# The root of the mean square in the key weights' table, a new order on the vector engines, and hand-placed buffers moved by 32 bytes

## The chip, the cores and the metric

The kernel runs on all 8 NeuronCores of one Trainium2 chip, as one program with other data on each core. Its time is the device time in microseconds of the slowest core. The engines of a core are TensorE (PE), VectorE (DVE), ScalarE (ACT), GpSimd (POOL) and SyncE (SP); POOL and SP issue nearly all DMAs.

## The reference

One step of a one-layer hybrid encoder. A prompt of 1024 frames and 16 meta tokens, and 32 new frames of a running stream, pass through a normalisation, one input projection, two branches (retention and "FoX" forgetting attention), gates, an output projection and an MLP:

```python
xn = rmsnorm(h, norm1_g)                       # h * rsqrt(mean(h*h) + EPS) * g
z = jnp.einsum('btd,de->bte', xn, w_in)        # rq, rk, rv, rg, fq, fk, fv, ff, ga, gb
rk = rotary(rk, pos) * RET_QK_DIM ** -0.5      # retention: 4 heads, keys of 128, values of 256
new_state = exp(lg * c_len) * state + einsum('bhmd,bhmv->bhdv', kf * exp(lg * (c_len - 1.0 - n)), vf)
s = q k^T * FOX_DIM ** -0.5 + cq - ck          # FoX: 8 heads of 128, softmax, then p @ v
m = sigmoid(ga) * (ret_o @ w_ret_out) + sigmoid(gb) * (fox_o @ w_fox_out)
h = h + m @ w_o;  h = h + relu(rmsnorm(h, norm2_g) @ w_ff1) ** 2 @ w_ff2
```

All is float32, and the outputs are the new frames, the retention states and the FoX keys, values and gates.

## The kernel before, in words

Each core owns 128 prompt frames and 4 of the 32 sample frames. Keys and values are needed of all frames, so every core projects all of them: seven blocks of 128 frames of the other cores (blocks 0 to 6), one block of the 16 meta tokens and 32 sample frames ("few", block 7), and its own block ("own", block 8). A product in float32 is made of three in the rounded format fp32r: an operand is split into a high part (written by ACT, a copy or scaled copy into fp32r) and a low part (written by DVE, the operand less its high part), and `three` multiplies low by high (L766), high by low (L767) and high by high (L768). In each the activations are the stationary operand and the weights, 512 columns, the moving one.

The root of the mean square is not applied to the activations ahead of the projection; it is known late, from the rows of x (`x_rows`, squared by ACT with a running sum, L1181), and scales results.

The stages that the change touches, in PE's order:

- `rk`, blocks 0 to 8: retention keys. `x_first` (blocks 0 to 3) arrives in eight pieces with the weights' pieces. `x_rest` (4, 5, then 6), `x_few` and `x_own` follow on SP's queue. ACT's `x_high(c)` and DVE's `x_low(c)` split them (L1173, L1477). DVE's `key_rows(b)` rotates a block's keys out of the PSUM banks into `k_weighted_rows` (L1508 to L1520).
- `kx(0)`: the prior state of the retention is not built from values of the other frames. Instead PE forms x^T times weighted keys, half of x's columns at a time, over blocks 0 to 7: `x_again` rows (x, loaded once more by POOL, 512 columns) are the stationary operand, the weighted key rows the moving one. ACT's `key_weights(b)` writes the high part of the keys times a table `kprior` (decay per row and head, L1192, L1194 for the few rows), DVE's `key_rows_low(b)` the low part (L1545). ACT's `x_again_high(i)` and DVE's `x_again_low(i)` split the rows of x (L1228, L1556), and the square of the root is their scale in the kernel before.
- the query strips `rq` for few and own, `kx(1)` for the other half of the columns, then `rv` and the state, the FoX keys (`FOX_ROWS`, 18 strips), the FoX values (344 columns), the attention and the dense rest.

The order of each engine's work is written out by hand: every engine's block is a list of instructions with semaphore waits, so an instruction that waits holds up all that stands behind it on its engine. POOL's list begins with five small fills, waits for the first piece of `x_rest`, loads `x_rows` 0 to 8 through a ring of four buffers (a load waits for the square of the block four before), waits for all nine squares, then loads `x_again` 0 to 15 through a ring of six. ACT's list is all four `x_high`, then squares with `key_weights` between them, the square root, then the `x_again` splits. DVE's `x_roots` finishes the root with small steps (L1459 to L1536) once all nine squares are there. SP's list is the early loads, the constants, `x_then_h_T` (the frames of this core, transposed, to which the output is added near the end), and the weights unit by unit.

In the FoX key loop ACT squares each strip's heads (L1289), takes a square root (L1161, once DVE has sent the mean) and copies the turned rows of the strip before (`fox_turned`, L1273) out of a PSUM bank; PE's state products at L901 wait for that bank for the first strips.

SBUF holds first the named buffers (`sb`), then a region in which `place(kib, ...)` puts buffers by hand at an offset in KiB. That region begins where the small tiles end. `under` puts a buffer in the place of one that comes later.

Of the kernel before, what the change touches and what calls it, by code (L numbers as in the profile page):

```python
# [183 lines left out]
def layer(nc, x_tok, x_few, x_own, x_mine_T, x_first, x_rest, state_ret, cache_kT, cache_v, cache_logf, norm1_gT, b_forget, q_norm_gT, k_norm_g,  # L184
# [30 lines left out]
    for i in range(SPLIT_SLOTS):  # L215
        if i == 2:
            kxr_hi = under("k_weighted_rows_hi", ctx, [P, NB - 1, RH * P], F32R)
        if i == 3:
            with ExitStack() as s:
                xs_hi = s.enter_context(nc.sbuf_tensor("x_rows_again_hi", [P, AGAIN, 512], F32R))  # L220
                xs_more, xs_more_lo = (under(n, ctx, [P, 512], d) for n, d in (("x_rows_again4", F32), ("x_rows_again_lo4", F32R)))
                s.enter_context(nc.sbuf_tensor("to_x_rows_again5", [P, 512], F32))
                xs_last, xs_last_lo = (under(n, ctx, [P, 512], d) for n, d in (("x_rows_again5", F32), ("x_rows_again_lo5", F32R)))
# [73 lines left out]
    xs = [place(56 + 2 * i, f"x_rows_again{i}", [P, 512]) for i in range(4)] + [xs_more, xs_last]  # L297
    xs_lo = [place(56 + 2 * i, f"x_rows_again_lo{i}", [P, 512], F32R) for i in range(4)] + [xs_more_lo, xs_last_lo]
# [75 lines left out]
    prior_in = sem("prior_weights_landed")  # L374
    dec_in = sem("decays_landed")
# [20 lines left out]
    r_ok = sem("x_root_ready")  # L396
    root_v = sem("mean_square_ready")
# [90 lines left out]

    def x_again_root(i, m):

        b = i % (NB - 1)
        return rtx[0:m, 2, b:b + 1] if b < OTHERS else x_root(B_FEW, m)
# [91 lines left out]
    with ctx, nc.Block() as block:  # L584

        @block.sync
        def _(sp):
# [58 lines left out]
        CONSTS = 16 * 9  # L646

        @block.gpsimd
        def _(pool):
# [9 lines left out]
            pool.wait_ge(xT_in[0], 16)  # L659
            for b in range(NB):  # L660
# [4 lines left out]
                pool.dma_start(xr[b % 4][0:m, :], x_tok[c0:c1, :]).then_inc(x_in[b % 4], 16)  # L665

            pool.wait_ge(x_sq, NB)
            for i in range(2 * (NB - 1)):
                half, b = divmod(i, NB - 1)
                m = again_rows(b)  # L670
                c0 = block_cols(b)[0]
                c1 = c0 + m
                if i >= AGAIN:
                    pool.wait_ge(kx_used, i - AGAIN + 1)
                pool.dma_start(xs[i % AGAIN][0:m, :], x_tok[c0:c1, 512 * half:512 * half + 512]).then_inc(xs_in[i % AGAIN], 16)
# [473 lines left out]
        def _(act):  # L1149
# [67 lines left out]
            act.wait_ge(r_ok, 1)  # L1217


# [5 lines left out]
            def x_again_high(i):  # L1225
                m = again_rows(i % (NB - 1))
                act.wait_ge(xs_in[i % AGAIN], 16 * (i // AGAIN + 1))
                ins = nc.scalar.activation(xs_hi[0:m, i % AGAIN, :], xs[i % AGAIN][0:m, :], ACT.Copy, scale=x_again_root(i, m))  # L1228
                if m == NM:
                    ins = nc.scalar.activation(xs_hi[stacked(2), i % AGAIN, :], xs[i % AGAIN][0:NM, :], ACT.Copy, scale=x_again_root(i, m))  # L1230
                ins.then_inc(xs_hi_ok, 1)

            for b in range(3):
                x_again_high(b)
            key_weights(B_FEW)
            for b in range(3, AGAIN):
                x_again_high(b)
            wait_turn(act, G_ROOT)
            nc.scalar.copy(root_mine[:], turn(G_ROOT)[:, 0:MINE]).then_inc(turn_read[G_ROOT % 2], 1)
            for b in range(AGAIN, NB - 1):  # L1240
                x_again_high(b)
# [33 lines left out]
            for i in range(len(FOX_ROWS)):  # L1275
# [16 lines left out]
                root(rt, m, 4)  # L1292
                if i:
                    fox_turned(i - 1)
# [751 lines left out]
```

## Time and profile before

| | us |
|---|---|
| median of 3 runs | 641.87 (641.07 to 652.23) |
| the profiled execution | 637.6 |
| its span, slowest core (0) | 635.8 |
| spans of the cores | 630.3 to 635.8 |
| PE busy | 624.6 (98%) |
| DVE, ACT, POOL busy | 271.1, 192.8, 57.2 |

The span goes from the first to the last instruction of a core. PE's busy time is modelled and overlaps: a matmul of 512 columns is shown with 0.39 us although the next starts some 0.23 us later, so the distance between starts is the time that a matmul costs. Idle time of PE stands in brackets behind an instruction, with what released it. PEclk is the share of the clock that the chip granted to PE.

### The profile page before, as it was taken

Reading aid. Unit: us, or ns where it says so; the run is one execution under the profiler, and the core shown is the slowest. Engines: PE = TensorE matmul, PEld = TensorE weight load, DVE = VectorE, ACT = ScalarE, POOL = GpSimd, SP = SyncE. Lnnn points to the kernel's source line nnn. Section 1 sums busy time; section 2 is a strip of 40 time slices with the busy share of each in tenths; the row PEclk is TensorE's granted clock in tenths of the full one; section 3 lists DMA queues with packets and bytes.
Section 4 is the critical chain, followed back from the end, with each engine's and each line's share of the span. In section 5 each row is a group of like instructions: output and inputs, shape, how many; then the busy total and the mean of one; then the engine's idle time right before and its main releaser. Section 6 shows DMA issues by size and latency. Waiting matters only on the chain.

```text
span 635.8 us, 10267 instructions; the slowest of 8 cores (630.3 to 635.8 us)
## 1 busy us (share of the span) xinstructions
PE 624.6 (98%) x4212; PEld 569.6 (90%) x4212; DVE 271.1 (43%) x679; ACT 192.8 (30%) x520; POOL 57.2 (9%) x106
## 2 busy tenths in 40 slices
PE   9997899999999999999999999999999999999998
PEld 8886688888668888899999999999899999999998
DVE  4696976644556444532234026665201333331000
ACT  5685633332422342310311434444220011110000
POOL 0112111000001211100000202222000000000000
PEclk9998899999999999999999999999999999999999
DMA  8975425433103311310107865999998999999300
GB/s 238 279 232 164 143 67 185 166 133 133 34 20 110 139 55 50 102 67 23 67 1 268 245 224 168 282 285 272 319 336 312 333 349 335 345 347 328 132 19 18
DMA packets 26207, 116.44 MB, mean 183 GB/s; under 512 B 4872, under 2 KB 6440, under 8 KB 17072
## 3 DMA queue, kind: packets, MB, share of 16 engines
q1 hardware_dynamic: 17184, 86.04, 39.9%
q0 software_dynamic: 8832, 29.73, 15.9%
q8 instruction: 34, 0.56, 0.4%
q14 instruction: 13, 0.11, 0.1%
q10 hardware_dynamic: 144, 0.00, 0.0%
HBM read 108.28 MB, written 7.48 MB: 182 GB/s over the span
## 4 chain that ended last, share of the span: by engine, by line
PE 86%; DMA 5%; ACT 4%; DVE 2%; SPq 2%; issue 1%; POOL 0%; ACTq 0%; DVEq 0%
PE banks L979 24%; PE banks L766 14%; PE banks L768 13%; PE banks L767 13%; PE banks L1143 9%; PE banks L1040 3%; DMA x_rest_T<-x_rest 2%; PE banks L794 2%; PE banks L795 2%; DMA x_rows<-x_tok 2%; ACT x_squares L1181 1%; PE banks L1028 1%; ACT k_weighted_rows_hi L1192 1%; PE banks L923 1%; DMA x_rows_again<-x_tok 1%; SPq L598 1%
## 5 line engine op out<-in xcount | busy, mean ns | idle before, releaser
L766 PE MATMUL banks<-w_hi,x_first_lo 128*128 128x344 f32 (+1 forms) x176 | 63.2, 359 | 0.0
L768 PE MATMUL banks<-w_hi,x_first_hi 128*128 128x344 f32 (+1 forms) x176 | 62.5, 355 | 0.0
L767 PE MATMUL banks<-w_lo,x_first_hi 128*128 128x344 f32 (+1 forms) x176 | 62.1, 353 | 0.0
L766 PE MATMUL banks<-w_hi,x_rest_lo 128*128 128x512 f32 (+1 forms) x144 | 52.5, 364 | 0.0
L768 PE MATMUL banks<-w_hi,x_rest_hi 128*128 128x512 f32 (+1 forms) x144 | 51.6, 358 | 0.0
L767 PE MATMUL banks<-w_lo,x_rest_hi 128*128 128x512 f32 (+1 forms) x144 | 51.3, 356 | 0.0
L568 DVE TENSOR_TENSOR w_lo<-w_raw,w_hi 128x2048 fp32r<-128x2048 f32 (+2 forms) x24 | 37.2, 1580 | 25.4 <-ACT w_hi L563 25.4
L766 PEld LDWEIGHTS banks<-w_hi,x_first_lo 128*128 128x128 f32 x176 | 33.0, 188 | 3.9 <-issue 0.7
L768 PEld LDWEIGHTS banks<-w_hi,x_first_hi 128*128 128x128 f32 x176 | 33.1, 188 | 3.6
L1289 ACT ACTIVATE row_squares<-banks 128x128 f32<-128x128 f32 x64 | 16.8, 277 | 63.9 <-PE banks L768 63.9
L767 PEld LDWEIGHTS banks<-w_lo,x_first_hi 128*128 128x128 f32 x176 | 33.1, 188 | 3.4
L563 ACT CAST w_hi<-w_raw 128x2048 fp32r<-128x2048 f32 (+2 forms) x24 | 31.4, 1336 | 5.8 <-DMA w_raw<-w_strips 5.6
L766 PEld LDWEIGHTS banks<-w_hi,x_rest_lo 128*128 128x128 f32 x144 | 27.0, 188 | 3.7 <-issue 0.7
L979 PE MATMUL banks<-x_mine,w_plain 128*128 128x132 f32 x256 | 30.1, 276 | 0.0
L979 PE MATMUL banks<-x_mine,w_raw 128*128 128x132 f32 x256 | 30.1, 276 | 0.0
L768 PEld LDWEIGHTS banks<-w_hi,x_rest_hi 128*128 128x128 f32 x144 | 27.1, 188 | 3.3
L767 PEld LDWEIGHTS banks<-w_lo,x_rest_hi 128*128 128x128 f32 x144 | 27.1, 188 | 3.1
L979 PEld LDWEIGHTS banks<-x_mine,w_raw 128*128 128x128 f32 x256 | 29.5, 190 | 0.0
L979 PEld LDWEIGHTS banks<-x_mine,w_plain 128*128 128x128 f32 x256 | 29.4, 190 | 0.0
L979 PE MATMUL banks<-h_gained,w_extra 128*128 128x132 f32 x256 | 29.3, 276 | 0.0
L766 PE MATMUL banks<-k_weighted_rows_hi,x_rows_again_lo 128*128 128x512 f32 x56 | 23.7, 423 | 5.6 <-DVE x_rows_again_lo L1556 5.6
L979 PEld LDWEIGHTS banks<-h_gained,w_extra 128*128 128x128 f32 x256 | 29.0, 190 | 0.0
(335 smaller groups left out, 1272.3 us busy)
## 6 DMA issues: line engine op xcount, KB each, us to landing
w_raw<-w_own SPq DMA_DIRECT2D x21, 1024.0 KB, 17.0
w_plain<-w_own SPq DMA_DIRECT2D x21, 1024.0 KB, 15.4
w_extra<-w_own SPq DMA_DIRECT2D x18, 1024.0 KB, 15.3
w_raw<-w_strips SPq DMA_DIRECT2D x10, 1024.0 KB, 7.8
fkT_head<-fox_keys_T POOLq DMA_DIRECT2D x8, 536.0 KB, 6.3
neg_cumsum_bc<-neg_cumsum POOLq DMA_DIRECT2D x8, 536.0 KB, 7.8
w_raw<-w_fv SPq DMA_DIRECT2D x6, 688.0 KB, 5.4
x_rows<-x_tok POOLq DMA_DIRECT2D x8, 512.0 KB, 8.4
```

Of the source, the lines that this page charges most:

```text
L563: nc.scalar.copy(w_hi[s][:, c], w_raw[s][:, c]).then_inc(w_hi_ok, 1)
L568: nc.vector.tensor_tensor(w_lo[s][:, c], w_raw[s][:, c], w_hi[s][:, c], ALU.subtract).then_inc(w_lo_ok, 1)
L598: sp.dma_start(w_raw[k // 4][:, c], unit_src(k // 4)[:, c]).then_inc(w_row_landed[k], 16)
L766: nc.tensor.matmul(out, a_lo, b_hi, start=first, stop=False)
L767: nc.tensor.matmul(out, a_hi, b_lo, start=False, stop=False)
L768: return nc.tensor.matmul(out, a_hi, b_hi, start=False, stop=last)
L794: nc.tensor.matmul(dense(n)[:, 0:w], xf[:, k, :], wl[:, k % 4, :], start=k == 0, stop=False)
L795: mm = nc.tensor.matmul(dense(n)[:, 0:w], xf[:, k, :], wh[:, k % 4, :], start=False, stop=k == KC - 1)
L979: mm = nc.tensor.matmul(dense(n + c)[:, 0:MINE], plain_part(u, KC)[:, k, c * P:c * P + P], rhs[:, k, :], start=k == 0, stop=k == KC - 1)
L1040: mm = nc.tensor.matmul(ps[:, OUT, 0:P], PT[0:m, h % 2, b, :], V[0:m, b, h * P:h * P + P], start=b == 0, stop=b == B_OWN)
L1143: mm = nc.tensor.matmul(ps[:, first + o, 0:MINE], plain_part(v, 4)[:, kk, o * P:o * P + P], uT[:, f, :], start=f == 0, stop=f == FC - 1)
L1289: ins = nc.scalar.activation(sqj[0:m, e * P:e * P + P], src[0:m, e * P:e * P + P], ACT.Square, accum_out=ssq[0:m, i % 2, e:e + 1])
```

## The change

- The square of the root goes into the table: `x_roots` multiplies `kprior` by it (two small instructions on DVE, semaphore `kp_ok`), and `key_weights` waits for that. The `x_again` splits become plain copies and subtractions without a scale.
- ACT's order: squares and `x_high` alternate, `x_again_high(0)` comes ahead of the last square, then the square root, then `key_weights` and `x_again_high` in turn; the key weights of the few rows come after the first split of a query unit.
- DVE's order: `key_rows` and `x_low` alternate, `x_again_low(0)` and `x_roots`, then `key_rows_low` and `x_again_low` in turn; `key_rows` of the own block moves to the end.
- POOL starts to load `x_rows` when the last piece of `x_first` has landed, loads `x_again` 0 and 1 between `x_rows` 5 and 6, 2 and 3 after six squares, the rest after nine. The buffers of `x_again` change places for it.
- SP loads `x_then_h_T` behind the first unit of `rv`, with its own semaphore.
- In the FoX key loop `fox_turned(i - 1)` stands before the square root, not after it.
- `neg_max`, `row_sum` and `row_sum_inv` (9 columns each) become three parts of one tile of 40 columns.

```diff
@@ buffers
-                xs_more, xs_more_lo = (under(n, ctx, [P, 512], d) for n, d in (("x_rows_again4", F32), ("x_rows_again_lo4", F32R)))
+                xs_first, xs_first_lo = (under(n, ctx, [P, 512], d) for n, d in (("x_rows_again0", F32), ("x_rows_again_lo0", F32R)))
...
-    mx = sb("neg_max", [P, FH + 1])
-    lsum = sb("row_sum", [P, FH + 1])
-    linv = sb("row_sum_inv", [P, FH + 1])
+    row_stats = sb("neg_max_sum_inverse", [P, 40])
+    mx, lsum, linv = (row_stats[:, x * (FH + 1):(x + 1) * (FH + 1)] for x in range(3))
...
+    AGAIN_AT = {2: 60, 3: 62, 4: 56, 5: 58}
@@ SP
-            sp.dma_start(hT[:], x_mine_T).then_inc(const_in, 16)
             for u in range(2, UNITS):
                 load(u)
+                if u == U_RV:
+                    sp.dma_start(hT[:], x_mine_T).then_inc(h_in, 16)
@@ POOL
-            pool.wait_ge(xT_in[0], 16)
+            pool.wait_ge(x1_in[KC - 1], 16)
             for b in range(NB):
                 if b >= 4:
                     pool.wait_ge(x_sq, b - 3)
...
+                if b == 5:
+                    load_again(0)
+                    load_again(1)
-            pool.wait_ge(x_sq, NB)
-            for i in range(2 * (NB - 1)):
...
+            for i in range(2, 2 * (NB - 1)):
+                if i in (2, 4):
+                    pool.wait_ge(x_sq, 6 if i == 2 else NB)
                 if i >= AGAIN:
                     pool.wait_ge(kx_used, i - AGAIN + 1)
+                load_again(i)
@@ ACT
-            for c in range(len(X_CHUNKS)):
-                x_high(c)
-            act.wait_ge(pool_ok, 2)
-            act.wait_ge(prior_in, 32)
-            for b in range(NB):
-                x_square(b)
-                if 1 <= b < OTHERS:
-                    key_weights(b - 1)
-            root(rtx, P, NB)
-            key_weights(OTHERS - 1)
...
+            x_high(0)
+            act.wait_ge(pool_ok, 2)
+            x_square(0)
+            x_square(1)
+            x_high(1)
+            x_square(2)
+            x_square(3)
+            x_high(2)
+            x_square(4)
+            x_square(5)
+            x_high(3)
+            x_square(6)
+            x_square(7)
+            x_again_high(0)
+            x_square(8)
+            root(rtx, P, NB)
+            x_again_high(1)
+            act.wait_ge(kp_ok, 1)
+            for b in range(OTHERS):
+                key_weights(b)
+                if b + 2 < OTHERS:
+                    x_again_high(b + 2)
             wait_turn(act, G_ROOT)
             nc.scalar.copy(root_mine[:], turn(G_ROOT)[:, 0:MINE]).then_inc(turn_read[G_ROOT % 2], 1)
+            split_to(U_RQ)
+            key_weights(B_FEW)
+            x_again_high(B_FEW)
             split_to(U_RQ + 1)
...
-                root(rt, m, 4)
                 if i:
                     fox_turned(i - 1)
+                root(rt, m, 4)
@@ DVE, x_roots
+                nc.vector.tensor_tensor(kprior[:, 0:OTHERS, :], kprior[:, 0:OTHERS, :], square.unsqueeze(2).to_broadcast([P, OTHERS, RH]), ALU.mult)
+                nc.vector.tensor_scalar(kprior[0:NM, B_FEW, :], kprior[0:NM, B_FEW, :], x_root(B_FEW, NM), None, ALU.mult).then_inc(kp_ok, 1)
@@ DVE, order
             x_low(0)
-            x_low(1)
             dve.wait_ge(rot_in, 32)
             key_rows(0)
+            key_rows(1)
+            x_low(1)
+            key_rows(2)
+            key_rows(3)
             x_low(2)
-            key_rows(1)
+            key_rows(4)
             x_low(3)
-            for b in range(2, 6):
-                key_rows(b)
+            key_rows(5)
+            key_rows(6)
+            x_again_low(0)
             dve.wait_ge(prior_in, 32)
...
             x_roots()
+            for b in range(5):
+                key_rows_low(b)
+                x_again_low(b + 1)
             key_rows(B_FEW)
             key_rows_low(5)
+            x_again_low(6)
+            key_rows_low(6)
+            split_to(U_RQ)
+            key_rows_low(B_FEW)
+            x_again_low(B_FEW)
+            split_to(U_RQ + 1)
             key_rows(B_OWN)
...
+            dve.wait_ge(h_in, 16)
             for q in range(KC):
                 n = N_WO + q
```

## Rows read from the trace of the kernel before

**Rows 1.** The page's busy tenths of PE in 40 slices of 15.9 us.

```profile
PE   9997899999999999999999999999999999999998
```

**Rows 2.** PE's timeline, core 0: start, us, engine, line, operation, out<-in, count, [idle before].

```profile
29.18 0.40 PE L766 MATMUL banks<-w_hi,x_rest_lo 128*128 128x512 f32 x1
...
45.98 0.40 PE L794 MATMUL banks<-w_lo,x_few_hi_then_lo 128*128 128x512 f32 x1
...
54.86 0.39 PE L768 MATMUL banks<-w_hi,x_own_hi 128*128 128x512 f32 x1
58.76 0.77 PE L766 MATMUL banks<-k_weighted_rows_hi,x_rows_again_lo 128*128 128x512 f32 x1 [3.51 <-DVE x_rows_again_lo L1556]
...
71.61 0.47 PE L766 MATMUL banks<-k_weighted_rows_hi,x_rows_again_lo 128*128 128x512 f32 x1 [2.10 <-DVE x_rows_again_lo L1556]
...
85.32 0.40 PE L794 MATMUL banks<-w_lo,x_few_hi_then_lo 128*128 128x512 f32 x1
...
94.43 0.40 PE L766 MATMUL banks<-k_weighted_rows_hi,x_rows_again_lo 128*128 128x512 f32 x1
...
114.95 0.40 PE L794 MATMUL banks<-w_lo,x_few_hi_then_lo 128*128 128x512 f32 x1
```

**Rows 3.** One stretch: us, busy by engine (instructions), then granted clock, DMA share, GB/s.

```profile
58.00:61.00 3.00, 2.24 (x5) 1.83 (x6) 1.28 (x2) 1.08 (x2) 0.00 (x0) 0.57 0.70 206
```

**Rows 4.** The chain of waits, 0 to 38 us: start, us, what.

```profile
11.23 13.11 DMA x_rest_T<-x_rest
...
25.33 11.82 DMA x_rows<-x_tok
```

**Rows 5.** ACT's timeline, core 0.

```profile
20.60 0.72 ACT L1206 ACTIVATE x_first_hi<-x_first_T,norm_gain_T 128x512 fp32r<-128x512 f32 x1
24.37 5.72 ACT L1173 ACTIVATE x_rest_hi<-x_rest_T,norm_gain_T 128x256 fp32r<-128x256 f32 x16 [3.04 <-DMA x_rest_T<-x_rest]
...
35.44 1.06 ACT L1181 ACTIVATE x_squares<-x_rows 128x1024 f32<-128x1024 f32 x1 [1.20 <-DMA x_rows<-x_tok]
...
38.23 1.27 ACT L1192 ACTIVATE k_weighted_rows_hi<-k_weighted_rows,k_prior_weights 128x128 fp32r<-128x128 f32 x4
...
69.96 1.95 ACT L1228 ACTIVATE x_rows_again_hi<-x_rows_again,x_root_steps 128x512 fp32r<-128x512 f32 x3
```

**Rows 6.** DVE's timeline, core 0.

```profile
48.97 0.69 DVE L1508 TENSOR_TENSOR ret_normed_then_gated_T<-banks,cos_rows 128x512 f32<-128x512 f32 x1
...
51.03 2.19 DVE L1545 SCALAR_TENSOR_TENSOR k_weighted_rows_lo<-k_weighted_rows,k_prior_weights,k_weighted_rows_hi 128x128 fp32r<-128x128 f32 x8
53.13 0.17 DVE L1459 TENSOR_SCALAR x_root_steps<-x_square_sums 128x9 f32<-128x9 f32 x1
...
54.72 0.16 DVE L1534 TENSOR_TENSOR x_root_steps<-x_root_steps 128x7 f32<-128x7 f32 x1
...
85.53 1.41 DVE L1607 TENSOR_SCALAR kx_f<-banks,norm_gain_T 128x512 f32<-128x512 f32 x2 [4.43 <-PE banks L842]
...
91.14 2.74 DVE L1556 SCALAR_TENSOR_TENSOR x_rows_again_lo<-x_rows_again,x_root_steps,x_rows_again_hi 128x512 fp32r<-128x512 f32 x4
```

**Rows 7.** Cores: us from the first to the last instruction, mean granted clock.

```profile
core 3: 633.1 us, clock 0.997
```

**Rows 8.** PE's timeline, core 3: last own matmul of rk, first of the query strips.

```profile
57.81 0.39 PE L768 MATMUL banks<-w_hi,x_own_hi 128*128 128x512 f32 x1
...
82.19 0.40 PE L794 MATMUL banks<-w_lo,x_few_hi_then_lo 128*128 128x512 f32 x1
```

**Rows 9.** ACT in a FoX strip; PE's waits, 140 to 220: us, times, longest.

```profile
160.38 0.21 ACT L1161 ACTIVATE root_steps<-root_steps 128x4 f32<-128x4 f32 x1 [0.30 <-DVE root_steps L1459]
...
PE banks L901 <- ACT fkT_stage L1273: 0.9, 3, 0.3
```

**Rows 10.** Issues: KB, us to landing; DVE splitting the rv units.

```profile
x_then_h_T<-x_mine_T SPq DMA_DIRECT2D x1, 528.0 KB, 12.7
...
109.02 4.49 DVE L568 TENSOR_TENSOR w_lo<-w_raw,w_hi 128x2048 fp32r<-128x2048 f32 x2 [1.19 <-ACT w_hi L563]
```

More of the change, by code:

```diff
@@ L220, in layer @@
                 xs_hi = s.enter_context(nc.sbuf_tensor("x_rows_again_hi", [P, AGAIN, 512], F32R))
-                xs_more, xs_more_lo = (under(n, ctx, [P, 512], d) for n, d in (("x_rows_again4", F32), ("x_rows_again_lo4", F32R)))
-                s.enter_context(nc.sbuf_tensor("to_x_rows_again5", [P, 512], F32))
-                xs_last, xs_last_lo = (under(n, ctx, [P, 512], d) for n, d in (("x_rows_again5", F32), ("x_rows_again_lo5", F32R)))
+                xs_first, xs_first_lo = (under(n, ctx, [P, 512], d) for n, d in (("x_rows_again0", F32), ("x_rows_again_lo0", F32R)))
+                s.enter_context(nc.sbuf_tensor("to_x_rows_again1", [P, 512], F32))
+                xs_second, xs_second_lo = (under(n, ctx, [P, 512], d) for n, d in (("x_rows_again1", F32), ("x_rows_again_lo1", F32R)))
         w_under_hi.append(under(f"w_plain{i}", ctx))
@@ L296, in layer @@
     sinr = place(114.25, "sin_rows", [P, NB, P // 2])
-    xs = [place(56 + 2 * i, f"x_rows_again{i}", [P, 512]) for i in range(4)] + [xs_more, xs_last]
-    xs_lo = [place(56 + 2 * i, f"x_rows_again_lo{i}", [P, 512], F32R) for i in range(4)] + [xs_more_lo, xs_last_lo]
+    AGAIN_AT = {2: 60, 3: 62, 4: 56, 5: 58}
+    xs = [xs_first, xs_second] + [place(AGAIN_AT[i], f"x_rows_again{i}", [P, 512]) for i in range(2, AGAIN)]
+    xs_lo = [xs_first_lo, xs_second_lo] + [place(AGAIN_AT[i], f"x_rows_again_lo{i}", [P, 512], F32R) for i in range(2, AGAIN)]
     kxt = place(64, "kx_f32", [P, 2, RH * P])
@@ L374, in layer @@
     prior_in = sem("prior_weights_landed")
+    h_in = sem("x_mine_landed")
     dec_in = sem("decays_landed")
@@ L1227, in x_again_high @@
                 act.wait_ge(xs_in[i % AGAIN], 16 * (i // AGAIN + 1))
-                ins = nc.scalar.activation(xs_hi[0:m, i % AGAIN, :], xs[i % AGAIN][0:m, :], ACT.Copy, scale=x_again_root(i, m))
+                ins = nc.scalar.copy(xs_hi[0:m, i % AGAIN, :], xs[i % AGAIN][0:m, :])
                 if m == NM:
-                    ins = nc.scalar.activation(xs_hi[stacked(2), i % AGAIN, :], xs[i % AGAIN][0:NM, :], ACT.Copy, scale=x_again_root(i, m))
+                    ins = nc.scalar.copy(xs_hi[stacked(2), i % AGAIN, :], xs[i % AGAIN][0:NM, :])
                 ins.then_inc(xs_hi_ok, 1)
[L1233 to L1237, printed above, removed]
+            x_high(0)
[20 more added lines that the diff above has]
+                    x_again_high(b + 2)
             wait_turn(act, G_ROOT)
             nc.scalar.copy(root_mine[:], turn(G_ROOT)[:, 0:MINE]).then_inc(turn_read[G_ROOT % 2], 1)
-            for b in range(AGAIN, NB - 1):
-                x_again_high(b)
+            split_to(U_RQ)
+            key_weights(B_FEW)
+            x_again_high(B_FEW)
             split_to(U_RQ + 1)
```

39 lines of the change are left out of this document (12 added, 27 removed).

## The prediction

> **What bounds the kernel now.** I began with the page's busy slices [rows 1]: TensorE (PE) is at nine tenths or more almost throughout, so the time is PE's work plus the holes in it, and the holes lie in the fourth and fifth slice, 48 to 79 us. The PE timeline shows them [rows 2]. The nine key blocks `rk` end with the last own matmul at 54.86 (busy to 55.25). The products `kx(0)` (7 blocks of 12 matmuls and 4 short ones) start at 58.76 after 3.51 us idle, stop once more for 2.10 us before 71.61, and the query strips follow at 85.32: 30.46 us from the last own matmul. The same 84 matmuls in `kx(1)`, undisturbed, take 114.95 - 94.43 = 20.52 us with the four short ones, 0.244 us for each of 84. So `kx(0)` needs 20.5 + 0.5 (two root matmuls) + 0.4 (end of rk) = 21.4 us. Nine us are lost: 5.6 idle, and the rest a lower clock: in 58 to 61 us the granted clock is 0.57, mostly the 1.2 GHz level, after the idle stretch [rows 3].
>
> The chain of waits says who is late [rows 4]: x_rest lands at 24.34, only then does GpSimd (POOL) load x_rows, which take 11.82 us; then ScalarE's (ACT) squares with key weights between them, the root, the loads of x_rows_again, their splits. The second stop is ACT waiting for the last, short key rows.
>
> **The change part by part, on core 0.**
>
> POOL asks for x_rows when the last x_first piece has landed, at the latest 20.60, instead of after x_rest, 24.34 [rows 4, 5]: 3.7 us earlier. The four loads then share the DMA engines with the rest of x_rest, x_few and x_own. Bounds: all 3.7 us kept (first square at 31.7), or none (35.44). I take 0.8 us lost: first square 32.5, second 34. x_rest has at most 3.7 us of such company (20.6 to 24.34), which at an even share delays it by 0 to 1.9 us. POOL needs part of that time to issue, so I take 0.3. ACT and DVE split it in about 3.9 us, to 28.2 before, and PE wants it at 29.18 [rows 2, 5]: nothing, 0.9 as bound.
>
> ACT then has nine squares (1.15 each), three x_high (6.6 together: 9.87 us of such work between 24.37 and 35.44, less 3.3 for the first), and one x_again: 32.5 + 10.4 + 6.6 + 0.7 = 50.2 for the last square, against 52.85. The key weights are out of that row.
>
> VectorE (DVE) comes to the root later than ACT: seven key_rows of 2.06 [rows 6] are 14.4, splits as long as ACT's 6.0, one x_again_low 0.7, and 2.4 idle, because x_low(1) now waits for an x_high behind two squares. From 28.2 that is 51.7. The root chain takes 1.75 [rows 6]; the two new multiplications into the key weights' table are like its 0.16 to 0.17 us steps, 0.4 with their wait. The table is scaled at 53.8. First key weights 1.2 (four in 1.27), first low part 1.1: PE starts `kx(0)` at 56.1, 0.85 idle instead of 3.51; I count no lower clock after so short a stop.
>
> From there ACT makes a block in 1.27 + 0.65, DVE in 1.1 + 0.7, PE uses one in 2.8 [rows 2, 5, 6]. The scale leaves the x_again splits and goes into a table; that is worth at most 0.06 us each, hidden. The x_again loads 0 to 3 leave before the last square, so they lie under rk. The few-row key weights, which made the second stop, now come after the sixth load: DVE has their low part at about 74.8, PE wants it at 76.2. So `kx(0)` ends at 56.1 + 0.5 + 20.5 = 77.1: **8.2 us** earlier.
>
> key_rows of the own block moves behind all this; DVE gets to the read-out of `kx(0)` at 79.7, not at once. From there to the first low part of `kx(1)` it took 91.14 + 0.7 - 85.53 = 6.3 us [rows 6], so 86.0. PE arrives at 77.1 + 9.1 = 86.2. Nothing, with 0.2 to spare; 0 to 2 us as bounds.
>
> The 528 KB of x_then_h_T leave the early queue, where they took 12.7 us beside x_rows, and go behind the first rv unit on SP [rows 10]. SP's second rv unit queues behind it. That unit's low part was ready at 113.5, and PE wanted it 1.9 us after 114.95: 3.3 us to spare for a transfer of about 1.5 (the stretch 58 to 61 moved 206 GB/s, which would make it 2.6). Nothing. The final additions wait on h_in far later.
>
> In the fox loop ACT copies the turned rows before its square root, so not after DVE's reply [rows 9]. PE stood at L901 for that copy three times, 0.9 us together: **0.9 us**. The root comes about 0.3 us later for DVE; its rows are used a strip of 5.6 us later.
>
> **The alignment.** Each small tile is padded to 32 bytes: three of 36 bytes took 192, one of 160 replaces them, and the hand-placed buffers start at byte 107,776 (842 x 128), not at 107,808. The trace has both kinds: 72 matmuls on x_rest (hand-placed) stand (45.98 - 29.18)/72 = 233 ns apart, 40 of the same shape on x_few and x_own, which begin at a multiple of 128, (94.43 - 85.32)/40 = 228 [rows 2]. If the address makes these 5.6 ns, the 336 fox-key matmuls gain 1.9 us and the 84 of `kx(1)` 0.5: **2.4 us**; rk and `kx(0)` are not counted, since the DVE chain sets their end. Bounds: 0, and 672 x 6.6 = 4.4. Nothing excludes a loss as large, though no row shows one. I take 2.4, as address is the difference of the two kinds that I can name.
>
> The Trainium skill, "TensorE: Matmul & The Clock Gate", Part 2: What happens when you issue a matmul, says that the moving stream and the weight load have independent read ports, so that loading the next weights takes nothing from the running matmul. By it the stationary tile's address would be worth nothing and the time 635.3, not 632.9. The rows with only that tile exchanged differ, so I don't follow it, but it makes the first rival.
>
> **The sum.** Core 0: 635.8 - 8.2 - 0.9 = 626.7. But the slowest core counts. Core 3 had 633.1, and only 82.19 - 57.81 = 24.4 us in the stage where core 0 had 30.5 [rows 7, 8]. At best it falls to 21.4, so 633.1 - 3.0 - 0.9 = 629.2. The slowest core thus gains 6.6, not 9.1, and 2.4 more by alignment: 9.0. The profiled run was 637.6, 1.8 over its span; the median of the runs, 641.87, is 4.3 above it. I put the gain on the median: **632.9**, its own range 630 to 635.
>
> **Rivals.**
> *Alignment gives nothing* (the spacing has another cause): 641.87 - 6.6 = 635.3. For it: the `kx(1)` matmuls average 233 too (20.52 less 0.92, over 84), though two thirds have their stationary tile at a multiple of 128. Against: nothing else that I see separates x_rest from x_few.
> *The timed runs lose more in that stage.* They are 4.3 us above the profiled one, and a slower-clocked `kx(0)` on one core, like core 0's, would explain it. Then the slowest core gains core 0's whole 30.5 - 21.4 = 9.1, 0.9, and up to 4.4: 627.5. For it: the range among cores in that stage is 6 us; against: no row shows the timed runs.
> *The gain is hidden by the next wait*: DVE 2 us late at `kx(1)`, and a clock drop of 1.5 with it: 636 to 637. For it, the margin of 0.2; against, the clock on a short stop.
> *Slower: the root comes late.* Now every key weight waits for it, where before seven of eight were ready. If x_rows land no earlier (37.2) and the ring of four loads takes long round trips, the table comes at 60 or later. From 61 on, `kx(0)` ends on core 0 as late as before and later than before on the others; at 64 the slowest core ends some 2 us later: 644. Against: 11.82 us for four loads at once was the slow case.
>
> **How the numbers follow.** Forecast 0.42, alignment nothing 0.25, timed runs lose more 0.20, hidden 0.08, root late 0.05. The range 626 to 639.5 leaves out most of the last case and the ends of the third and fourth. A change of 2%, about what a measurement of this kernel can tell from none, is 12.8 us: below 629.0. The third case lies there, with a little of the forecast: faster 0.23, within 0.74, slower 0.03.
>
> **What will show it.** `kx(0)` starting about 1 us after rk, with no second stop and a granted clock of 1.00 in 55 to 77; the query strips near 77 on core 0 and no core above 80; x_rest's first matmul still near 29; `kx(1)` starting without a stop; no wait at L901; fox-key matmuls 228 ns apart instead of 233. I am wrong if the table's scaling comes after 56, if a wait for x_again_low stands before `kx(1)`, or if the cores differ by more than 4 us still.

## The result: 637 us, about half of the gain that was forecast

The changed kernel takes **636.87 us** (median of 18 runs; 641.85 for the kernel before beside it, also 18), ratio **0.994 (95%: 0.992 to 0.996)**. The gain is 4 to 5 us where 9.0 was forecast. Three later comparisons with the kernel before, below, gave 0.991 to 0.994. Times and spans that I average are those of executions in which no die ran at a lower clock than the other, as in the ratios.

On core 0, the core of the prediction's sum, nearly every step came as written. PE's timeline of core 0 in the changed kernel, to be laid beside [rows 2] (start, us, engine, line, operation, [idle before]):

```profile
29.60 0.39 PE L770 MATMUL banks<-w_hi,x_rest_lo 128*128 128x512 f32 x1
...
55.17 0.39 PE L772 MATMUL banks<-w_hi,x_own_hi 128*128 128x512 f32 x1
55.97 0.47 PE L770 MATMUL banks<-k_weighted_rows_hi,x_rows_again_lo 128*128 128x512 f32 x1 [0.42 <-DVE k_weighted_rows_lo L1557]
...
77.27 0.40 PE L798 MATMUL banks<-w_lo,x_few_hi_then_lo 128*128 128x512 f32 x1
...
86.98 0.47 PE L770 MATMUL banks<-k_weighted_rows_hi,x_rows_again_lo 128*128 128x512 f32 x1 [0.46 <-issue]
...
107.27 0.40 PE L798 MATMUL banks<-w_lo,x_few_hi_then_lo 128*128 128x512 f32 x1
```

From the last own matmul to the query strips it takes 77.27 - 55.17 = 22.10 us instead of 30.46: **8.4 us** less, forecast 8.2. There is no second stop, and the stretch that had the low clock [rows 3] runs at the full one (us, busy by engine, granted clock, DMA share, GB/s):

```profile
58.00:61.00 3.00, 3.00 (x16) 2.27 (x15) 3.00 (x10) 3.00 (x10) 0.54 (x1) 1.00 1.02 431
```

One thing is new: `kx(1)` starts at 86.98 after a stop, 9.71 us behind the strips' start where it took 9.11 [rows 2].

In the FoX strips the copy of the turned rows now stands ahead of the square root in ScalarE's (ACT's) timeline, where the root had waited for VectorE (DVE) first [rows 9]:

```profile
161.12 0.60 ACT L1282 COPY fkT_stage<-banks 128x512 f32<-128x512 f32 x1
161.58 0.24 ACT L1165 ACTIVATE root_steps<-root_steps 128x4 f32<-128x4 f32 x1
```

The wait of 0.9 us for that copy is gone from PE's waits, and the stretch from the first FoX key matmul to the first FoX value matmul took 117.8 to 117.9 us on all eight cores, 119.2 before: 1.3 us. Its two ends on core 0, first before, then changed:

```profile
146.87 0.48 PE L766 MATMUL banks<-w_hi,x_first_lo 128*128 128x512 f32 x1
...
266.04 0.42 PE L766 MATMUL banks<-w_hi,x_first_lo 128*128 128x344 f32 x1
```

```profile
139.23 0.48 PE L770 MATMUL banks<-w_hi,x_first_lo 128*128 128x512 f32 x1
...
257.11 0.42 PE L770 MATMUL banks<-w_hi,x_first_lo 128*128 128x344 f32 x1
```

So core 0 went from 635.8 to 629.0. But the time is that of the slowest of eight cores, and that is another core now. The list of cores of the changed kernel's profiled execution (640.66 us, one of the longest of its 18 runs):

```profile
core 0: 629.0 us, clock 1.000
core 1: 631.2 us, clock 1.000
core 2: 628.4 us, clock 1.000
core 3: 631.0 us, clock 1.000
core 4: 636.3 us, clock 0.992
core 5: 627.5 us, clock 1.000
core 6: 630.3 us, clock 0.997
core 7: 637.9 us, clock 0.992
```

What held cores 4 and 7 is in PE's waits (line, what it waited for, us in total, times, longest), first core 4, then core 7:

```profile
PE banks L770 <- DVE fkT_head_lo L1804: 3.0, 2, 2.5
PE banks L770 <- DVE k_weighted_rows_lo L1557: 2.3, 1, 2.3
```

```profile
PE banks L816 <- ACT x_first_hi L1210: 3.9, 1, 3.9
PE banks L770 <- DVE fkT_head_lo L1804: 2.5, 2, 2.0
```

The reader is to see that three of the four stand outside the stage that the change rebuilds: on the attention's head loads (up to 13.4 and 12.9 us from issue to landing on cores 4 and 7, 8.8 on core 0), and on the first rows of x.

### The profile page after: what moved, and what is told of

Its sections match the earlier page's. It is cut to its first block, busy times and chain, and to the rows that moved or that the text cites. A ratio compares the mean times of both kernels' runs of the same rounds, so it can differ in the third digit from the quotient of the medians.

```text
span 637.9 us, 10269 instructions; the slowest of 8 cores (627.5 to 637.9 us)
## 1 busy us (share of the span) xinstructions
PE 625.2 (98%) x4212; PEld 570.2 (89%) x4212; DVE 271.7 (43%) x681; ACT 189.9 (30%) x520; POOL 57.3 (9%) x106
## 4 chain that ended last, share of the span: by engine, by line
PE 89%; DMA 6%; ACT 2%; DVE 1%; issue 1%; POOL 0%; SPq 0%; DVEq 0%; POOLq 0%; ACTq 0%
PE banks L983 22%; PE banks L770 15%; PE banks L772 14%; PE banks L771 14%; PE banks L1147 9%; PE banks L798 2%; PE banks L799 2%; DMA fkT_head<-fox_keys_T 2%; PE banks L1044 2%; DMA few_fkT<-fox_keys_T 2%; PE banks L927 1%; DMA x_first_T<-x_first 1%; DMA x_rows_again<-x_tok 1%; PE banks L1032 1%; PE banks L816 1%
## 5 line engine op out<-in xcount | busy, mean ns | idle before, releaser
L798 PE MATMUL banks<-w_lo,x_few_hi_then_lo 128*128 128x512 f32 (+1 forms) x72 | 26.6, 371 | 0.5 <-DVE w_lo L565 0.5
```

The source lines that it names most:

```text
L798: nc.tensor.matmul(dense(n)[:, 0:w], xf[:, k, :], wl[:, k % 4, :], start=k == 0, stop=False)
```

## The experiments

One execution shows one draw of eight cores. Each run lists the span of all eight, and the runs below come in five sets, each with the kernel before beside it. So I worked out two means over executions, that of all cores and that of the slowest core (with the standard error), and the mean time. The executions behind the result above are not in the table, as no spans of the kernel before stand beside them; there the changed kernel had 631.2 and 634.5, 1.5 and 2.2 more than in the later sets. Between the five sets the kernel before differs by up to 0.7 and 0.9.

```
kernel                              executions  mean core      slowest core   time
before                                  71      633.9 +- 0.1   637.0 +- 0.2   639.1
changed                                 17      629.7 +- 0.1   632.4 +- 0.2   634.2
three tiles again                        9      629.8 +- 0.2   632.4 +- 0.2   634.6
before, one tile                        10      634.2 +- 0.3   637.4 +- 0.7   639.4
before, FoX exchange only                9      632.4 +- 0.2   634.8 +- 0.2   637.0
x_rows asked for late                    4      631.5 +- 0.2   634.5 +- 0.4   636.5
x_then_h_T early                        10      631.1 +- 0.2   634.9 +- 0.5   637.2
ScalarE's order altered                 13      629.0 +- 0.1   632.3 +- 0.3   634.5
  and x_again 0 behind the root         10      628.2 +- 0.2   631.8 +- 0.4   633.7
three squares fewer                      4      629.7 +- 0.2   631.9 +- 0.3   633.8
  and ScalarE's order altered            4      628.3 +- 0.3   630.9 +- 0.6   632.9
x_rest cast first                        6      629.7 +- 0.4   632.7 +- 0.4   634.6
  and both alterations                   5      628.2 +- 0.2   630.9 +- 0.7   632.9
```

The change is worth 4.3 us on the mean core and 4.6 on the slowest.

**The changed kernel again.** 

> The changed kernel once more, beside the others of this set. Theory A: the core that ends last is set by stalls that the change causes in the attention stage, since its cores now run more nearly in step; in the profile of the changed kernel the stretch from the attention's first matmul to the down projection was 226.5 to 232.5 us over the cores, where it was 226.5 to 227.8 before. Then this profile again shows at least two cores over 229 us there. Theory B: those stalls are chance, found in any kernel; then the cores over 229 are others or none, and the ratio to the kernel before stays at 0.994 (0.992 to 0.996).

Ratio 0.991 (0.987 to 0.994). Only core 1 and core 2 came above 228.4 in the attention, at 228.7 and 228.5, none above 229: theory B on the cores, with a ratio below the 0.994 that it named. The long stalls of cores 4 and 7 were a draw; core 6 of the kernel before with only the FoX exchange had 230.6 there too.

**The three tiles apart again, and one tile in the kernel before.** In the first:

```diff
-    row_stats = sb("neg_max_sum_inverse", [P, 40])
-    mx, lsum, linv = (row_stats[:, x * (FH + 1):(x + 1) * (FH + 1)] for x in range(3))
+    mx = sb("neg_max", [P, FH + 1])
+    lsum = sb("row_sum", [P, FH + 1])
+    linv = sb("row_sum_inv", [P, FH + 1])
```

> The changed kernel with the three small tiles again apart, so that the hand-placed buffers begin 32 bytes further on, as before; all else as after. Theory A: the address is worth next to nothing in time, since the matmuls on x_rest went only from 233.3 to 232.4 ns apart; 672 of them give 0.6 us, so the time is within 1 us of the changed kernel's and the ratio to the kernel before 0.994 to 0.996. Theory B (the term of the forecast): 2.4 us come from the address, so this kernel is 2.4 us slower than the changed one, ratio 0.998. In the trace, by A the kx matmuls are still found at 229 ns on some cores and at 233 on others; by B all of them are at 233.

> The kernel before with only the three small tiles made one. Theory A (address worth 0.6 us): ratio 0.999, x_rest matmuls 232.4 ns apart instead of 233.3, kx(0) and the other stages as before. Theory B (2.4 us): ratio 0.996.

Ratios 0.992 (0.989 to 0.995) and 1.001 (0.998 to 1.004): removing the alignment costs 0.1 us on the mean core and 0.0 on the slowest (0.4 and 0.1 beside the changed kernel of its own set), adding it to the kernel before gives nothing.

The FoX key strips, which hold 336 of the matmuls of the term, show it most sharply, since the eight cores agree there within 0.1 us. Their stretch took 119.2 us before and 119.0 to 119.1 with one tile (its two ends on core 0 below), 118.0 to 118.1 with the three tiles apart and 117.8 to 117.9 in the changed kernel: the address gives 0.15 us there, where 1.9 were forecast. In the changed kernel these matmuls stand 232.5 to 233.1 ns apart on x_first and x_rest, and not 228.

```profile
142.25 0.48 PE L765 MATMUL banks<-w_hi,x_first_lo 128*128 128x512 f32 x1
...
261.28 0.42 PE L765 MATMUL banks<-w_hi,x_first_lo 128*128 128x344 f32 x1
```

Theory A on the time, though in one point neither: with the tiles apart no core's `kx` matmuls stand 229 ns apart. The address does change the spacing, as core 4 shows in the same stretch of `kx(0)`, first in the changed kernel of this set, then with the tiles apart:

```profile
64.02 0.39 PE L772 MATMUL banks<-k_weighted_rows_hi,x_rows_again_hi 128*128 128x512 f32 x1
...
71.80 0.39 PE L770 MATMUL banks<-k_weighted_rows_hi,x_rows_again_lo 128*128 128x512 f32 x1
```

```profile
64.17 0.39 PE L772 MATMUL banks<-k_weighted_rows_lo,x_rows_again_hi 128*128 128x512 f32 x1
...
71.88 0.40 PE L772 MATMUL banks<-k_weighted_rows_lo,x_rows_again_hi 128*128 128x512 f32 x1
```

These are 34 steps of 228.8 ns, and 33 of 233.6. But x_rest's own matmuls, on which the term was built, went only from 233.3 to 232.4 ns, and 84 `kx` matmuls 4.6 ns closer, found in `kx(0)` on 14 of 32 cores of the changed kernel, are at most 0.4 us on such a core.

**Only the FoX exchange, in the kernel before.**

```diff
-                root(rt, m, 4)
                 if i:
                     fox_turned(i - 1)
+                root(rt, m, 4)
```

> The kernel before with only the two lines exchanged in the fox loop, so that the turned rows are copied ahead of the square root. From the traces the stretch from the first fox key matmul to the first fox value matmul went from 119.2 to 117.9 us on all cores with the whole change. Theory A: all 1.3 us are the exchange's: this kernel shows 117.9 there, no wait at the fox transposes (L901 before), and ratio 0.998. Theory B: 0.9 are the exchange's and 0.4 the address's: 118.3 and ratio 0.9986.

Ratio 0.995 (0.992 to 0.998); the stretch took 118.0 to 118.1 us on all cores, 1.15 less; against the kernel before in its set the mean core fell by 1.3 and the slowest by 2.0. Nearer theory A: the exchange alone carries 1.15 of the 1.3 us, the address 0.15 (as above), and the rest of the change is worth 3 us on the mean core.

**x_rows asked for late; x_then_h_T early.**

```diff
-            pool.wait_ge(x1_in[KC - 1], 16)
+            pool.wait_ge(xT_in[0], 16)
```

```diff
+            sp.dma_start(hT[:], x_mine_T).then_inc(h_in, 16)
             for u in range(2, UNITS):
                 load(u)
-                if u == U_RV:
-                    sp.dma_start(hT[:], x_mine_T).then_inc(h_in, 16)
```

> The changed kernel with GpSimd asking for x_rows only when the first half of x_rest has landed, as before. Theory A: the early request carries the gain at kx(0): the squares come 2 to 3.7 us later and kx(0) starts 2 to 3 us later after more idle time (3.5 to 4.5 instead of 1.5 on average), the time is 2 to 3 us above the changed kernel's, ratio to before 0.995. Theory B: the order of the work on ScalarE and VectorE carries it and the loads were never late once the key weights left the row: kx(0) starts at most 0.7 us later, ratio 0.991.

> The changed kernel with x_then_h_T loaded on the early queue again, ahead of the weight units, as before. Theory A: those 528 KB then run beside x_rows, which land 1 to 2 us later, and the idle time ahead of kx(0) grows by as much: time 1 to 2 us above the changed kernel's, ratio to before 0.993. Theory B: they share nothing with x_rows that matters, time and idle as after, ratio 0.9906. In neither does anything change behind kx(1).

Ratios 0.996 (0.994 to 0.997) and 0.996 (0.994 to 0.998). I call the time from the start of the last own matmul to that of `kx(0)` the gap; about 0.23 us is the least on any core. It averaged 3.5 and 2.5 us over the cores, against 1.7 in four profiles of the changed kernel. Theory A in both, the second by more than it said. Against the table's row of the changed kernel the one move carries 1.9 us on the mean core and 2.1 on the slowest, the other 1.5 and 2.6; the changed kernel did not run in this set, and by the distance to the set's own kernel before it is 1.4 and 2.0, and 1.0 and 2.5. No run has the root's move into the table, or the new order on ScalarE and VectorE, without these two moves, so what they give by themselves stays open.

**ScalarE's order altered.** What makes the new stop? On core 1, where it was longest, ScalarE and VectorE of the changed kernel did this:

```profile
67.66 0.62 ACT L1219 CAST x_rows_again_hi<-x_rows_again 128x512 fp32r<-128x512 f32 x1 [5.12 <-DMA x_rows_again<-x_tok]
...
77.08 1.91 ACT L560 CAST w_hi<-w_raw 128x2048 fp32r<-128x2048 f32 x1
```

```profile
79.03 2.29 DVE L565 TENSOR_TENSOR w_lo<-w_raw,w_hi 128x2048 fp32r<-128x2048 f32 x1 [1.25 <-ACT w_hi L560]
81.24 0.74 DVE L1516 SCALAR_TENSOR_TENSOR ret_normed_then_gated_T<-banks,x_root_steps,cos_rows 128x512 f32<-128x512 f32 x1
...
83.47 1.40 DVE L1619 TENSOR_SCALAR kx_f<-banks,norm_gain_T 128x512 f32<-128x512 f32 x2
...
89.07 2.49 DVE L1568 TENSOR_TENSOR x_rows_again_lo<-x_rows_again,x_rows_again_hi 128x512 fp32r<-128x512 f32 x4
```

```profile
81.37 0.50 PE L798 MATMUL banks<-w_lo,x_few_hi_then_lo 128*128 128x512 f32 x1 [0.42 <-DVE w_lo L565]
...
89.86 0.47 PE L770 MATMUL banks<-k_weighted_rows_hi,x_rows_again_lo 128*128 128x512 f32 x1 [0.91 <-issue]
```

ScalarE stands 5.12 us for the load of x_again 6, whose slot PE frees only after block 0 of `kx(0)`. Behind it queue two blocks of key weights, the first query cast, the few-row key weights and the second query cast, 77.08. VectorE's low part of that unit starts at 79.03, the own block's key_rows follow, and so the read-out of `kx(0)` (83.47) and the first low part of `kx(1)` (89.07).

```diff
             for b in range(OTHERS):
                 key_weights(b)
-                if b + 2 < OTHERS:
+                if b + 3 < OTHERS:
                     x_again_high(b + 2)
+                elif b + 3 == OTHERS:
+                    split_to(U_RQ)
+            x_again_high(OTHERS - 1)
...
-            split_to(U_RQ)
             key_weights(B_FEW)
```

> The changed kernel with ScalarE's order altered: it casts the first query unit ahead of the last two blocks of key weights, and splits x_again 6 behind both, so that nothing stands behind that load. Theory A: the new wait before kx(1), 9.10 to 10.94 us from the query strips to kx(1) where 9.10 is the least, comes from ScalarE, which stood 3.6 (core 0) and 5.1 us (core 1) for the load of x_again 6 with the few-row key weights and the cast of the second query unit queued behind it. Then the stretch is 9.1 on all cores and the mean core span falls by the 0.9 us that the mean of the stretch (10.0) lies above 9.1; ratio to the kernel before 0.989 where the changed kernel had 0.9906. Theory B: VectorE sets it, by key_rows of the own block standing ahead of the read-out of kx(0), whatever ScalarE does: the stretch stays at 9.7 to 10.9 and the time as after.

> The changed kernel with ScalarE's order altered, again. It had 9.10 us from the query strips to kx(1) on all eight cores, against 10.0 on average, but its ratio to before (0.992) did not lie below that of the changed kernel (0.9906, another set). Theory A: the 0.9 us are gained in full, as the mean core span said (5.4 below before, the changed kernel 4.3): beside the changed kernel it is 0.5 to 1.5 us faster. Theory B: a wait later in the kernel takes them back: times equal within 0.4, and the attention's stretch grows by 0.9.

> The changed kernel beside the two altered ones of this set, for a comparison on one chip at one time. The mean span over all cores and runs lay 4.3 us below that of the kernel before (629.4 against 633.7) and the mean of the slowest cores 4.5 below (632.3 against 636.8). If the gain of the slowest core is that of the mean core, both differences are 4 to 5 us again; if the slowest core is one particular core with a stall of its own, the two differ by more than 2 us.

The stop is gone: the strips to `kx(1)` take 9.10 us on all sixteen cores. Core 1 of the first run:

```profile
71.75 1.91 ACT L560 CAST w_hi<-w_raw 128x2048 fp32r<-128x2048 f32 x1
```

```profile
86.55 0.40 PE L772 MATMUL banks<-w_hi,x_own_hi 128*128 128x512 f32 x1
86.78 0.40 PE L770 MATMUL banks<-k_weighted_rows_hi,x_rows_again_lo 128*128 128x512 f32 x1
```

Theory A on the place. And yet the time is the same: ratios 0.992 (0.990 to 0.994) and, beside the changed kernel's 0.994 (0.992 to 0.996), 0.994 (0.991 to 0.996). The mean core fell by 0.7 us over all sets and by 1.1 beside the changed kernel, the slowest by 0.1, with an error of 0.3 to 0.5. So the times are equal, as theory B of the second run has it, but not for its reason: no later stretch took the gain back. The 32 cores of four profiles of the changed kernel point to why. Nine had no stop ahead of `kx(1)` (under 0.25 us); their gap was 2.9 us and their span 631.0 on average. The 23 with one had a gap of 1.2 us and a span of 629.8. The stop falls on cores that start `kx(0)` after a short gap, and these end 1.2 us ahead of the others on average. In three of the four profiles the slowest core had none, but a gap of 2.8 to 4.4 us. Core 6, the slowest of the third profile:

```profile
54.72 0.39 PE L772 MATMUL banks<-w_hi,x_own_hi 128*128 128x512 f32 x1
58.98 0.76 PE L770 MATMUL banks<-k_weighted_rows_hi,x_rows_again_lo 128*128 128x512 f32 x1 [3.87 <-DVE k_weighted_rows_lo L1557]
...
81.72 0.40 PE L798 MATMUL banks<-w_lo,x_few_hi_then_lo 128*128 128x512 f32 x1
...
90.82 0.40 PE L770 MATMUL banks<-k_weighted_rows_hi,x_rows_again_lo 128*128 128x512 f32 x1
```

```profile
58.00:62.00 4.00, 3.02 (x7) 2.47 (x8) 4.00 (x14) 4.00 (x13) 0.00 (x0) 0.59 0.99 403
```

It idled 3.87 us, then ran at 0.59 of the clock, and needed 22.74 us for `kx(0)` where core 0 needed 21.30: the old picture of [rows 2, 3], on another core.

**x_again 0 behind the root**, with ScalarE's order altered too.

```diff
-            x_again_high(0)
             x_square(8)
+            x_again_high(0)
...
-            x_again_low(0)
             dve.wait_ge(prior_in, 32)
             x_roots()
+            x_again_low(0)
```

> As the kernel with ScalarE's order altered, and besides the first x_again block is split behind the root's work: ScalarE squares block 8 before it splits x_again 0, and VectorE does the root and the table before the low part of x_again 0. Theory A: the idle time ahead of kx(0), 0.2 to 2.8 us over the cores and 1.5 on average, is the chain from the last square to the first key weights; 0.6 to 0.7 us less stands in it, so the mean core span falls by 0.6 more than by ScalarE's order alone: 1.5 below the changed kernel, ratio to before 0.988. Theory B: x_rows land too late on the cores that idle, so moving splits gives nothing: the mean of that idle time stays at 1.4 to 1.7.

> The changed kernel with ScalarE's order altered and the first x_again split behind the root, again. Theory A: both changes add up, 1.1 to 1.9 us below the changed kernel of this set, the idle time ahead of kx(0) about 0.3 to 0.6 below its. Theory B: only ScalarE's order gives something, 0.5 to 1.0 below, the idle time unchanged.

Ratios 0.990 (0.988 to 0.992) and 0.994 (0.991 to 0.996): the two sets disagree on the time. The gap fell to 1.2 and 1.0 us, the mean core by 0.7 below ScalarE's order alone; whether the slowest gains stays open.

**Three squares fewer.** What makes the late cores late? These two kernels leave out the last three loads of x_rows, their squares and the waits for them.

```diff
-            for b in range(NB):
+            for b in range(6):
...
-            x_square(6)
-            x_square(7)
...
-            x_square(8)
...
-                    pool.wait_ge(x_sq, 6 if i == 2 else NB)
+                    pool.wait_ge(x_sq, 6)
...
-                dve.wait_ge(x_sq, NB)
+                dve.wait_ge(x_sq, 6)
```

> The changed kernel without the last three loads of x_rows and their squares (blocks 6, 7 and 8; their roots are then taken of a constant): the root comes 5 us or more earlier and no core can wait for it. Theory A: the slowest core is the one whose kx(0) starts late; over 24 cores of the changed kernel the ten or so with more than 2 us idle there, some of them with 1.5 us more for kx(0), set the end. Then, with 0.2 us idle and kx(0) at 21.1 to 21.3 on all cores, the mean core falls by 1 to 1.8 us, the slowest by 2 to 3: time 631.5 to 632.5 where the changed kernel has 634.5, ratio 0.989. Theory B: every core then reaches the read-out of kx(0) early and waits ahead of kx(1), as the early cores do now (10.9 instead of 9.1): mean core gains under 0.5, slowest 1.0 to 1.5. Theory C: the slowest core is made by the first key strips and the attention stage, and it falls by less than 0.7.

> As the kernel without the last three squares, and with ScalarE's order altered so that nothing waits ahead of kx(1). Theory A: alone, the altered order moved the mean core by 1.1 us and the slowest by nothing, since cores that start kx(0) late reach kx(1) without a wait; here no core is late, so all gain it: slowest core 0.5 to 1.8 us below the kernel without the last three squares, 9.10 us ahead of kx(1) on all cores, time 630 to 631.5, ratio 0.987. Theory B: the altered order changes the slowest core by nothing here either, ratio as for the kernel without the last three squares.

Ratios 0.991 (0.988 to 0.994) and 0.990 (0.987 to 0.993). None of the theories had this: the gap was still 1.4 and 1.3 us on average. With ScalarE's order altered the stop ahead of `kx(1)` is gone here too, the mean core is 1.4 us lower and the slowest 1.0, with an error of 0.7: whether the slowest gains here stays open. Core 4 of the first, with 3.26, shows VectorE and then ScalarE:

```profile
33.68 2.40 DVE L1483 SCALAR_TENSOR_TENSOR x_rest_lo<-x_rest_T,norm_gain_T,x_rest_hi 128x128 fp32r<-128x128 f32 x8 [1.64 <-ACT x_rest_hi L1177]
...
45.69 2.41 DVE L1483 SCALAR_TENSOR_TENSOR x_own_lo<-x_own_T,norm_gain_T,x_own_hi 128x128 fp32r<-128x128 f32 x8 [1.82 <-ACT x_own_hi L1177]
```

```profile
53.13 0.21 ACT L1165 ACTIVATE x_root_steps<-x_root_steps 128x9 f32<-128x9 f32 x1 [4.91 <-DVE x_root_steps L1465]
```

ScalarE stands 4.91 us for VectorE. On this core VectorE's queue is the later one, and it had stopped twice for casts that ScalarE does only behind squares, whose rows land late.

**x_rest cast first.**

```diff
+            x_high(1)
             x_square(0)
             x_square(1)
-            x_high(1)
             x_square(2)
```

> The changed kernel with ScalarE casting the second part of x_rest ahead of squares 0 and 1 instead of behind them. In the changed kernel ScalarE stands 2 to 4 us for the first x_rows ahead of square 0, and VectorE stands 0.4 to 2.9 us at 34 us for that cast, after which it works without a gap to the root at 51 to 53. Theory A: VectorE's queue sets the root on most cores, which is why three squares fewer changed nothing; here its stop at 34 us is gone, the root comes 1 to 2 us earlier on the cores where VectorE was last, the idle time ahead of kx(0) falls from 1.7 to 0.8 on average, mean core 0.7 to 1.0 below the changed kernel (629.7), slowest 0.5 to 1.5, ratio 0.9915. Theory B: on the late cores it is the loads of x_rows and x_own that set it (VectorE stands 1.3 to 3.9 us for x_own there), so the early cores gain and the slowest do not: ratio as the changed kernel's, 0.9935.

> As the kernel with x_rest's second cast ahead of the squares, and with ScalarE's order altered behind the root and the first x_again split behind it. Theory A: all three add: idle time ahead of kx(0) 0.4 to 0.6 on average, 9.10 us ahead of kx(1) everywhere, mean core 627.5 to 628, slowest 630 to 631, time 632 to 633, ratio 0.989 to 0.990. Theory B: the late cores are late by their loads: mean 628.3, slowest as the changed kernel's, ratio 0.993.

> The changed kernel beside these two: mean core 629 to 630.5, slowest 632 to 634.5, ratio 0.991 to 0.994. By theory A each of the two others is faster by 0.7 or more; by theory B they are within 0.5 of it.

Ratios 0.993 (0.991 to 0.994), 0.990 (0.988 to 0.992), and 0.991 (0.990 to 0.993) for the changed kernel beside them. Alone, the cast first takes the gap from 1.7 to 0.9 us in its profile (theory A on the start), and the strips to `kx(1)` take 10.1 us as before, so that the stretch from the last own matmul to `kx(1)` is 0.9 us shorter there. But the profiled execution, with a mean core of 628.0, was the lowest of six; over the six the mean core gains nothing. Whether the shorter gap holds in the other five is not on record, so this stays open. With ScalarE's order altered too, gap 0.6 and no stop, the mean core is 1.4 us below the changed kernel's. Close to theory A, its slowest core has 630.9 and its time is 1.0 us below in the same set, with overlapping intervals: it surely beats the kernel before, by 1.0%, and probably the changed one.

## Why the prediction was wrong

**Right: the root's chain on core 0.** These are the first square in ScalarE's timeline, and VectorE's root and the end of the table's scaling:

```profile
30.55 1.06 ACT L1185 ACTIVATE x_squares<-x_rows 128x1024 f32<-128x1024 f32 x1 [3.51 <-DMA x_rows<-x_tok]
```

```profile
51.02 0.17 DVE L1468 TENSOR_SCALAR x_root_steps<-x_square_sums 128x9 f32<-128x9 f32 x1
...
52.90 0.21 DVE L1545 TENSOR_SCALAR k_prior_weights<-k_prior_weights,x_root_steps 16x4 f32<-16x4 f32 x1
```

First square 30.55 (32.5 forecast, and 31.7 was called the best case), last square 49.05 (50.2), root on VectorE 51.02 (51.7), table scaled 53.1 (53.8), `kx(0)` 55.97 (56.1), its end 77.27 (77.1). That the start is right to 0.2 us is partly luck: the first square was 2.0 us early, the row of squares took 18.5 us for 17.7, and from the table to `kx(0)` it took 2.9 for 2.3. Core 0 was a good draw as well: its gap was 0.8 us, those of 32 cores 0.2 to 4.4. ScalarE ahead of VectorE at the root, and 2.4 us of idle time for VectorE behind x_high, were foreseen; that VectorE's row makes other cores late was not. Nothing was lost by x_then_h_T behind the first rv unit, as forecast: from `kx(1)` to the first FoX key matmul it took 52.4 us before and after.

**Right: the FoX exchange**, 1.15 us by itself for 0.9. Where the other 0.25 us came from was not looked into.

**Wrong: the alignment**, 2.4 us forecast, 0.0 to 0.4 measured. The step that failed is "address is the difference of the two kinds that I can name". With the same address, x_few and x_own stay at 227 ns and x_rest at 232, so the address does not separate the kinds. This rival (0.25) came true, but not by itself: it forecast 635.3 on a median of 641.87, a gain of 6.6 where 4 to 5 came. The Trainium skill, "TensorE: Matmul & The Clock Gate", Part 2: What happens when you issue a matmul, has it that loading weights and streaming have a read port each. The prediction drew from it that the address is worth nothing, and set that aside; on the time the runs agree (0.1 us on the mean core), while the 228.8 and 233 ns of `kx(0)` show that the place of the tiles is not without any effect.

**Wrong: "Nothing, with 0.2 to spare" at `kx(1)`.** The stop is 0.6 us on core 0, 0.9 on the mean of 32 cores, up to 1.9. The chain was laid through VectorE alone, and its start, the read-out at 79.7, came at 80.60. What was left out is ScalarE's stand of 3.6 us (core 0) for x_again 6, with the second query cast behind it. But with the altered order, which takes this stop away, the mean core fell by 0.7 to 1.1 us and the slowest by 0.1.

**Wrong: the slowest core.** "At best it falls to 21.4, so 633.1 - 3.0 - 0.9 = 629.2" took the two slow cores of one execution as the ones to watch and let every core start `kx(0)` on time. Before, the stretch that the change rebuilds (last own matmul to `kx(1)`) took 35.7 us on average over 24 cores of three profiles of the kernel before and its two small variants, not core 0's 39.6; its least is 21.4 + 9.1 = 30.5. So 5.2 us stood there on the mean core, and the change took 2.4 of them, to 33.3 over 32 cores: `kx(0)` itself went from 24.2 to 21.6 us, the gap ahead of it only from 2.4 to 1.7, and the new stop added 0.9. The gap spreads: 1.7 us on average, 2.7 to 4.4 on seven of 32 cores, and six of those seven then took 22.5 to 22.9 us for `kx(0)`. With eight draws in an execution, one such core is nearly always there; each of the four profiles has one. So the slowest core's mean span fell by 4.6 us, to 632.4, and not by 6.6. The prediction's own sign of being wrong, cores that differ by more than 4 us still, came too: 627.5 to 637.9.

Of the 9.0 us forecast, then, 4.4 did not come on the slowest core: the 2.4 of the alignment all but wholly, and 2.0 of the 6.6.

The sum for the mean core, corrected: FoX strips 1.3, of which the exchange 1.15 and the alignment 0.15, and the root's stage 2.4, together 3.7 for 4.3 measured. What makes up the last 0.6 stays open: no other stretch of these profiles changed by more than 0.2 us.

**Wrong: the offset.** The profiled 637.6 was a low draw of the same distribution (637.71 was the lowest of the 18), not an execution that lacked 4.3 us of some cost. Putting the gain of a low draw's cores on the median did no harm here, but the rival built on that offset (0.20) had no ground.

## What to carry over

When the time is that of the slowest of several cores, take the cost of a stage as the mean over all cores and several profiles, and ask which core will be late after the change: a stage that is 9 us too long on the one core that you read may be 5 us too long on the average one. A stop that falls on cores that are ahead is mostly slack: removing it moved the mean core here by 0.7 to 1.1 us, and the slowest by 0.1. And where an engine's queue holds a load's wait, list everything behind it, on that engine and on the next.

## What the runs showed of the hardware

The same 84 matmuls with the same operands' shapes stood about 229 ns apart on some cores and 233 on others of one execution, and kept to it through most of `kx(0)`; with the hand-placed buffers 32 bytes further on only the second was seen (all cores of the kernel before and of the one with three tiles again). What chooses between them is open. On the clock: of the seven cores with the longest gap ahead of `kx(0)`, six took 22.5 to 22.9 us for it, the seventh and the other 25 took 21.1 to 21.9; behind the stop that is shown above the granted clock was 0.59 over 4 us, mostly the 1.2 GHz level, as in [rows 3].
